# The state scan of a hybrid decoder layer: sum and difference moved from VectorE to GpSimd, and the scan put behind the accumulation

### Which function is being tuned?

```python
def s5_ssm(u, a_re, a_im, log_dt, b_re, b_im, c_re, c_im, d_skip):
    # 32 channel groups of 16, each driving a complex state of 64
    dt = jnp.exp(log_dt)[:, None]
    a_bar = jnp.exp(lam * dt)
    b_bar = ((a_bar - 1.0) / lam)[..., None] * b_c
    bu = jnp.einsum("gph,bsgh->bsgp", b_bar, ug)
    _, states = lax.associative_scan(combine, (a_seq, bu), axis=1)   # x_t = a x_(t-1) + bu_t
    y = jnp.einsum("ghp,bsgp->bsgh", c_c, states).real + d * ug
...
# in the layer, beside it: dilated attention in 3 groups x 8 heads,
#   out_g = softmax(q k^T / 8) v, merged by the softmax denominators
# then: gates, projections, LayerNorm, SwiGLU, LayerNorm
```

### Which lines change?

GpSimd now adds the two turned products (`states_sum`) and writes the difference to HP (`states_difference`). The scan of a half leaves `states_scan` and becomes `states_decay`, which runs after the block's accumulation instead of before the normalising products and the accumulation. VectorE waits for GpSimd's difference of the half before (`g_hp`) ahead of the products and for its sum (`g_bs`) ahead of the scan.

```diff
@@ dve_program, end of a block
                     accumulate(e, it, bi - 1)
                 elif it:
                     accumulate(e, it - 1, 15)
+                if h is not None:
+                    states_decay(e, h)
@@ states_scan
         if h == 0:
             e.wait_ge(v_rmul, 192)
+        else:
+            e.wait_ge(g_hp, h)
         tt(e, BM1[:], PS[6], ec, ALU.mult)
         tt(e, BM2[:], PS[7], es2, ALU.mult)
         V["bm", h] = k[0]
-        tt(e, BM1[:], BM1[:], BM2[:], ALU.add)
+
+    def states_decay(e, h):
+        e.wait_ge(g_bs, h + 1)
         for i in range(4):
             gg = 4 * h + i
-            if i == 0:
-                own(e)
             mark(e.tensor_tensor_scan(out=BGS[:, i * 128:(i + 1) * 128],
...
@@ states_out
         tt(e, BM1[:], BGS[:], ec, ALU.mult)
         e.wait_ge(a_sw, 2 * (h + 1))
         tt(e, BM2[:], BM2[:], es2, ALU.mult)
-        if h == 0:
-
-            e.wait_ge(v_q, 48)
-            e.wait_ge(g_q, 48)
-        tt(e, HP[:, 4 * h:4 * h + 4, 1:128], BM1[:].rearrange("p (g c) -> p g c", g=4)[:, :, 0:127],
-           BM2[:].rearrange("p (g c) -> p g c", g=4)[:, :, 0:127], ALU.subtract)
-        V["hp", h] = k[0]
+        V["bo", h] = k[0]
@@ dve_scan_end
         states_out(e, 7)
+        e.wait_ge(g_hp, 8)
@@ chunk_outputs (TensorE)
-        e.wait_ge(v_gen, V["hp", 2 * q + 1])
+        e.wait_ge(g_hp, 2 * q + 2)
@@ pool_program, end of a block, behind the block's masks
+                h = scan_half(it, bi - 1)
+                if h is not None:
+                    states_difference(e, h)
+                h = scan_half(it, bi)
+                if h is not None:
+                    states_sum(e, h)
+        states_difference(e, 7)
         pool_mix(e)
@@
+    def states_sum(e, h):
+        e.wait_ge(v_gen, V["bm", h])
+        e.tensor_tensor(out=BM1[:], in0=BM1[:], in1=BM2[:], op=ALU.add).then_inc(g_bs, 1)
+
+    def states_difference(e, h):
+        e.wait_ge(v_gen, V["bo", h])
+        e.tensor_tensor(out=HP[:, 4 * h:4 * h + 4, 1:128], in0=BM1[:].rearrange("p (g c) -> p g c", g=4)[:, :, 0:127],
+                        in1=BM2[:].rearrange("p (g c) -> p g c", g=4)[:, :, 0:127], op=ALU.subtract).then_inc(g_hp, 1)
@@ SyncE's loads
-            e.wait_ge(v_gen, V["hp", 2 * q - 3])
+            e.wait_ge(v_gen, V["bo", 2 * q - 3])
...
-        e.wait_ge(v_gen, V["hp", 5])
+        e.wait_ge(v_gen, V["bo", 5])
```

More of the change, by code:

```diff
@@ L241, in build_program @@
     a_ec, g_hp0 = sem("a_ec"), sem("g_hp0")
+    g_bs, g_hp = sem("g_bs"), sem("g_hp")
     p_bu, a_sw, p_y, a_gel, p_yt = sem("p_bu"), sem("a_sw"), sem("p_y"), sem("a_gel"), sem("p_yt")
```

### What did one profiled run look like?

How to read it: one execution, slowest core, us unless ns; L and a number is a source line. 1 busy time by engine, 2 the same in 40 slices (tenths; PEclk the granted TensorE clock), 3 DMA queues, 4 the chain that set the end, 5 groups by cost and what they waited for, 6 DMA issues and landing times.

```text
span 1331.6 us, 20817 instructions; the slowest of 8 cores (1300.5 to 1331.6 us)
## 1 busy us (share of the span) xinstructions
PE 1202.8 (90%) x7528; PEld 617.8 (46%) x7528; DVE 687.1 (52%) x978; ACT 420.5 (32%) x543; POOL 369.8 (28%) x369
## 2 busy tenths in 40 slices
PE   5799989898788976689999997999999999999994
PEld 4554455464446454454444443444444444444442
DVE  6776665859495939952244543554332242143133
ACT  5452242333444135552215251423121121112111
POOL 4203544544253423203123434303110030021002
PEclk9888779999899985589999998999999999999998
DMA  9826886979591994399334425847254155226011
GB/s 164 175 91 155 119 122 106 121 128 123 100 111 36 122 190 144 114 244 273 131 111 158 174 79 207 298 153 259 80 206 158 48 188 176 95 80 237 1 27 68
DMA packets 45523, 185.59 MB, mean 139 GB/s; under 512 B 5520, under 2 KB 16528, under 8 KB 34960
## 3 DMA queue, kind: packets, MB, share of 16 engines
q0 software_dynamic: 14848, 66.62, 29.1%
q1 hardware_dynamic: 30576, 117.64, 26.8%
HBM read 193.73 MB, written 58.70 MB: 190 GB/s over the span
## 4 chain that ended last, share of the span: by engine, by line
PE 77%; DVE 10%; issue 6%; DMA 3%; ACT 3%; POOL 0%; DVEq 0%; POOLq 0%; ACTq 0%; SPq 0%
PE ps L1095 23%; PE ps L1115 11%; PE ps L803 10%; PE ps L1020 8%; PE ps L849 6%; PE ps L1062 4%; PE ps L904 3%; PE ps L817 2%; DVE BM L414 2%; PE ps L1035 2%; PE ps L1030 2%; PE ps L835 2%; PE ps L1005 1%; DMA xin<-x 1%; DMA XJ<-x 1%
## 5 line engine op out<-in xcount | busy, mean ns | idle before, releaser
L1095 PE MATMUL ps<-xT,WF 128*128 128x512 bf16 x1408 | 305.2, 379 | 0.2
L1095 PEld LDWEIGHTS ps<-xT,WF 128*128 128x128 bf16 x1408 | 137.4, 98 | 166.6 <-issue 1.6
L803 PE MATMUL ps<-xT,WB 128*128 128x512 bf16 x768 | 195.4, 405 | 10.9 <-DVE RC L345 6.7
L716 DVE TENSOR_TENSOR AT<-ps,SG 128x512 bf16<-128x512 f32 x88 | 60.9, 692 | 205.3 <-PE ps L1095 198.0
L1115 PE MATMUL ps<-Wdn,AT 128*128 128x512 bf16 x704 | 152.6, 379 | 1.9 <-DVE xT L649 1.9
L1418 POOL TENSOR_SCALAR_AFFINE_SELECT PB<-PB 128x512 bf16<-128x512 bf16 x150 | 108.4, 742 | 139.7 <-ACT PB L1155 139.7
L1478 POOL TENSOR_TENSOR PRE<-PRE,LN 128x1024 f32<-128x1024 f32 x16 | 37.5, 2343 | 356.3 <-DVE PRE L701 356.3
L1155 ACT ACTIVATE PB<-ps 128x1024 bf16<-128x1024 f32 (+1 forms) x96 | 80.1, 834 | 160.2 <-PE ps L817 159.1
L1314 ACT ACTIVATE SG<-ps 128x512 f32<-128x512 f32 x88 | 52.5, 597 | 219.2 <-PE ps L1095 213.8
L803 PEld LDWEIGHTS ps<-xT,WB 128*128 128x128 bf16 x768 | 74.1, 102 | 101.5 <-issue 56.6
L1020 PE MATMUL ps<-xT,WG 128*128 128x512 bf16 x512 | 115.7, 379 | 0.0
(11 more groups left out here) (165 smaller groups left out, 1468.7 us busy)
## 6 DMA issues: line engine op xcount, KB each, us to landing
WF<-ffb SPq DMA_DIRECT2D x44, 1024.0 KB, 7.4
WG<-gtb SPq DMA_DIRECT2D x24, 512.0 KB, 3.3
ffb<-w_ff POOLq DMA_DIRECT2D x11, 1024.0 KB, 40.7
XJ<-x POOLq DMA_DIRECT2D x16, 512.0 KB, 4.1
hscr<-HT POOLq DMA_DIRECT2D x16, 512.0 KB, 6.7
XJ<-hscr SPq DMA_DIRECT2D x16, 512.0 KB, 4.0
out<-PRE POOLq DMA_DIRECT2D x16, 512.0 KB, 3.3
WB<-w_qkv POOLq DMA_DIRECT2D x5, 1536.0 KB, 14.3
```

The source lines that it names most:

```text
L716: e.tensor_tensor(out=AT[:, f, :], in0=PS[1 + 2 * (f % 2)], in1=SG[:], op=ALU.mult).then_inc(v_at, 1)
L803: ins = e.matmul(PS[bank], lhsT=WB[it % 2][:, kt, off:off + 128], rhs=xT[:, kt, tc * 512:(tc + 1) * 512], start=(kt == 0), stop=(kt == NKT ...
L1095: ins = e.matmul(PS[2 * (f % 2) + which], lhsT=WF[kk % NWS][:, kt, which, (f % 2) * 128:(f % 2) * 128 + 128], rhs=xT[:, kt, qt * 512:(qt + ...
```

### What were the times without the change?

| what | value |
|---|---|
| measured time | 1318.44 us (median of 3; 1317.08 to 1318.9) |
| profiled execution, slowest core | 1331.6 us span |
| VectorE busy, 495 to 530 us | 31.1 of 35 us |
| VectorE busy, 530 to 560 us | 28.2 of 30 us |
| TensorE busy, 495 to 530 / 530 to 560 us | 25.6 / 17.6 us, granted clock 0.50 |
| GpSimd busy, 495 to 530 / 530 to 560 us | 12.9 / 9.6 us |
| start of the first product of half 0 to 7 | 496.2, 504.1, 511.7, 521.5, 530.5, 540.3, 549.4, 559.2 us |
| VectorE's wait for ScalarE's swap, eight halves | 0.7 us |
| the two normalising products of halves 2 to 7 together | 2.09, 1.37, 2.09, 1.37, 2.09, 1.37 us |

### Did it help?

New time over old: 1.0069, so slower.

| | before | after |
|---|---|---|
| time, median | 1318.14 us (1317.08 to 1318.9, 4 runs) | 1326.95 us (1325.24 to 1328.92, 4 runs) |
| ratio | 1 | 1.0069, 95% interval 1.0054 to 1.0084 |
| start of the first product to start of the last scan piece, each of the eight cores | 66.3 to 66.4 us | 72.9 to 73.0 us |
| start of the first product of half 0 to 7, profiled core | see the table above | 484.1, 493.0, 502.0, 512.0, 521.9, 531.9, 541.8, 551.8 us |
| the two normalising products of halves 2 to 7 | 2.09, 1.37, 2.09, 1.37, 2.09, 1.37 us | 2.36, 2.35, 2.36, 2.35, 2.36, 2.35 us |

The third line is the best measure of the stretch: it varies by 0.1 us between cores, whatever their clocks are.

What follows compares the result with a forecast made beforehand. VectorE was taken to pace the eight scan halves, with the end moving with the last scan; 2 us lost in halves 0 and 1, none in 2 to 6, 1.3 us in 7, about 3 us later: 1321.3 us, range 1316.5 to 1325.5.

Steps and rivals of the forecast that it cites:

- About 1 us stays open in every half: Behind the difference on GpSimd (about 1.75 us), VectorE has only one accumulation (0.68 us), leaving about 1 us of waiting.
- about 0.7 us: Scan right before the product of the states, so ScalarE's two swap copies of 0.63 us show as about 0.7 us waiting.
- Halves 0 and 1: First two scan halves: products, GpSimd add, scan, swap, product, GpSimd difference take 8.8 us against 7.9 and 7.5; 2 us lost.
- Halves 2 to 6: Middle scan halves, with normalising products filling GpSimd's time: 9.1 to 9.8 us against 9.0 and 9.8, no change.
- Half 7: Last scan moves behind 2.1 us of normalising and accumulating and loses a 0.8 us add: 1.3 us later.
- all of it on the chain: The whole loss, about 3 us, was placed on the chain of waits through the eighth scan to the output matmuls.
- The strongest other side: GpSimd needs about 1.1 us; each half gains 0.6 to 1 us, kernel about 1314 us; faster by over 0.2%: chance 0.14.

### Why the kernel got slower, and where the prediction was wrong

**Main cause: the sum on GpSimd.** It takes longer there (1.26 us by itself, up to 1.70 us beside VectorE's products, against 0.69 us on VectorE) and slows VectorE beside it. With only the difference moved to GpSimd the kernel took 1317.2 us against 1316.8 us before (ratio 1.0000), and the stretch from the first product to the last scan grew by 0.2 us. With the sum moved as well, and the scan left in its place, it took 1322.1 us and the stretch grew by 6.3 us. In the full change, leaving out three quarters of the columns of GpSimd's sum brought the stretch from 73.0 us back to 66.5 us and the kernel to 1316.6 us (ratio 0.9988 to the kernel before), with every other wait unchanged. Of that gain 1.8 us were waiting for the sum and 4.8 us the normalising products of VectorE, two of which stand in each of six scan halves: such a pair takes 1.5 us beside the short sum and 2.35 us beside the whole one.

**Why the work taken from VectorE brought nothing.** Sums and differences had taken 12.4 us of VectorE's time ahead of the last scan. They sit in one serial chain through one set of buffers, and the waits there came to 13.2 us more: 6.9 us for the difference, 4.5 us for ScalarE's swap and 1.8 us for the sum. The rest of the 6.7 us is slower operations and the later place of the last scan. Even with the short sum the stretch was no shorter than before (66.5 against 66.3 us): the other waits and the later scan had used up all that was taken off VectorE.

**Why the new place of the scan didn't help.** It hides the sum: 12.4 us of waiting, with the scan left ahead of the normalising products, became 1.8 us. But the scan then stands right before the product that needs the swap (5.6 us of waits in place of 0.7), GpSimd's sum falls on the normalising products (1.37 to 2.35 us a pair), and the last scan stands behind a pair and an accumulation. Net, the stretch was 0.4 us longer than with the scan left in place. The new order alone, with sum and difference both on VectorE, made the stretch 3.1 us longer (kernel 1321.5 us, ratio 1.0034).

Point by point:

- *What bounds the stretch.* The scan runs in eight halves, each from its first product to that of the next. The forecast said that VectorE paces it, and that the end moves with the last scan. It does: counted from the first product, the last scan came 6.7 us later on every core, and nothing behind it made that good.
- *Waits for difference and swap.* "About 1 us stays open in every half" measured 0.98 us; "about 0.7 us" for the swap measured 0.75 us. Right.
- *Halves 0 and 1.* Forecast 8.8 us each and 2 us lost, measured 8.9 and 2.4 us: near by luck, as two errors cancel. GpSimd's operation took 1.26 us with only VectorE's accumulation beside it, not 1.59, and the scan took 2.1 us beside the mask, not 1.45.
- *Halves 2 to 6: the step that failed.* The forecast said "9.1 to 9.8 against 9.0 and 9.8, no change", with the normalising products at the 1.4 and 2.1 us a pair of the kernel before, as mere cover for GpSimd's sum. They took 2.35 us in each half, and halves 3 and 5, which had taken 9.0 us, took 9.9. All five together lost 2.3 us. The forecast had priced those products from a trace in which GpSimd worked beside them only in halves 2, 4 and 6 (its masks, 2.09 us a pair) and not in the others (1.37 us); in the changed kernel GpSimd's sum stands beside them in all six.
- *Half 7.* Forecast 1.3 us later, measured 2.0 (5.75 us from product to end of scan against 3.75): a pair of 2.35 us where 1.4 us was priced.
- *The sum.* Forecast 2 + 0 + 1.3, about 3 us, measured 2.4 + 2.3 + 2.0, 6.7 us in the stretch, and 8.8 us in the kernel. The direction was right, the size was not: 1321.3 us was forecast and 1325.5 us was the upper bound, 1326.95 us came. The 6.7 us of the stretch alone give 1324.8 us; what took the kernel past the bound are 2.1 us more, which the forecast put at nothing ("all of it on the chain") and whose cause stays open.
- *The strongest other side.* It had GpSimd at about 1.1 us when VectorE waits, and each half faster by 0.6 to 1 us. The 1.26 us measured come close, but no half gained: with the scan left in place VectorE stood 1.55 us on average for each sum, which takes it 0.8 us itself with its issue, and 0.98 us for each difference, which takes it about 0.85 us.

**What stays open.** The kernel lost 8.8 us and, in a second set of runs, 9.7 us (ratio 1.0074 to 1317.1 us), the stretch 6.7 us both times. The lower ends of the intervals (1.0054 and 1.0048, so 7.1 and 6.3 us) leave room for an effect of chance. In the single profiled executions the eight cores needed 20.9 us on average from the last scan to the first GLU matmul before, and 21.4 and 21.8 us after; from there to the end 746.3 us before, 747.3 and 747.9 us after. The kernel with the difference alone needed 21.4 and 745.2 us with no loss of time, so each of these parts varies by as much without the cause in question. Both together, from the last scan to the end, took 768.8 and 769.7 us in the changed kernel and 766.6 to 768.3 us in the other six kernels, one execution each: the missing 2 to 3 us may lie there. With the quarter of the sum nothing of the kernel's loss was left (ratio 0.9988, 0.9970 to 1.0006), so they go with the sum or are chance. No run separates the two.

### To carry to other kernels

Work moved off the busy engine is worth its time only if nothing waits for it: price the move as the new serial chain (operation on the slower engine plus both handovers) less what the busy engine has to do meanwhile. Then look at what that covering work reads: if it reads two operands from SBUF while GpSimd reads too, it is a dear cover (here 10.6 us less waiting for pairs that took 13.9 us together instead of 8.0 us) and loses time itself. A short test such as a quarter of the moved operation, all waits kept, shows whether the length of that operation is the matter.

### What did the runs show of the hardware?

**GpSimd and VectorE slow each other where VectorE reads two operands from SBUF, not where one comes from PSUM.** The pair of normalising products (ACC and ZT, both in SBUF) took 1.37 us by itself and 2.35 us beside GpSimd's sum, which itself grew from 1.26 to between 1.57 and 1.70 us. The accumulation (PSUM and SBUF) stayed at 0.68 us with GpSimd's difference beside it, which stayed at 1.26 us. The Trainium skill, SBUF — State Buffer, section "Who interferes with whom", says just this: a VectorE instruction with two SBUF inputs contends with a GpSimd instruction that reads SBUF, one with at most one (outside the two-port modes) doesn't; by that rule the trace agrees. The Trainium skill, SBUF — State Buffer, section "Summary: rules for kernel authors", also has the second of the two block fully until the first is done; the spans fit this but don't prove it.

**The sum took 1.8 times as long on GpSimd.** The sum of two float32 tiles of 128x512 took 0.69 us on VectorE and 1.26 us on GpSimd. The Trainium skill, GPSIMD Engine Reference, section "Elementwise — side-by-side cycle accounting", gives 1.96 times for 2048 elements; the 1.8 times of this trace, at 512, is near it.

**The scan is stretched too.** Four scans took 1.37 us by themselves and 2.10 us where they started together with GpSimd's mask.

**TensorE's clock can drop in the output stage.** With the changed kernel, core 0's granted clock was 0.63 on average from 552 to 556 us: from 553 us on its output matmuls came every 0.21 us (the lower level, 1.2 GHz), while core 4 kept 1.00 (2.4 GHz) and had one every 0.11 us. Before that, core 0 had waited 2.2 us for the GELU. From the last scan to the first GLU matmul it took 22.5 us, core 4 20.8 us. The kernel before had such a core as well (core 2, 0.57 from 545 to 549 us after a wait of 2.0 us, and 22.5 us), so this is no mark of the change. Windows (us, busy time and count of PE, PEld, DVE, ACT, POOL, then granted clock, DMA share, GB/s) of core 0, then of core 4:

```profile
552.00:556.00 4.00, 3.75 (x22) 2.77 (x22) 0.00 (x0) 3.00 (x7) 0.47 (x1) 0.63 0.92 381
```

```profile
561.00:565.00 4.00, 4.00 (x45) 3.67 (x46) 0.64 (x1) 3.38 (x7) 0.17 (x1) 1.00 1.02 311
```
